# Joint attention: VectorE scales the older job between the two heads' maxima

### What does this kernel compute?

```python
def diff_attention(q, k, v, lam, lam_init, subln_g):
    s = jnp.einsum('bqhid,bkhid->bhiqk', q, k) * (HEAD_DIM ** -0.5)
    p = jax.nn.softmax(s.astype(jnp.float32), axis=-1)
    attn = (p[:, :, 0] - lam * p[:, :, 1]).astype(v.dtype)
    o = jnp.einsum('bhqk,bkhe->bqhe', attn, v)
    ...

def gqa_attention(q, k, v):
    ...
    s = jnp.einsum('bqgrd,bkgd->bgrqk', q, k) * (HEAD_DIM ** -0.5)
    p = jax.nn.softmax(s.astype(jnp.float32), axis=-1).astype(v.dtype)
    o = jnp.einsum('bgrqk,bkgd->bqgrd', p, v)
    ...
```

### What does the change do?

Within a step VectorE takes the maximum of the first head, then the reciprocal and the first scaling of the older job, then the maximum of the second head, and then what is left of the older job. The instructions, their shapes and the other engines' programs are the same. In jobs 0 to 15 the first scaling is that of the second softmax (L2230), and what is left is the combination (L2233); in jobs 16 to 31 each scaling is one head's.

```diff
+            def maximum(j, b):
+
+                dve.wait_ge(a_s, 2 * j + b + 1)
+                sums = banks[:, 2 + 2 * b:4 + 2 * b, :].rearrange("p a t -> p (a t)")[:, 0:NK]
+                dve.tensor_reduce(B2["nm"][:, j % 2, b:b + 1], sums, AX.X, ALU.max, negate=True).then_inc(a_max, 1)
+
             for j in range(ATT_JOBS + 1):
+                i = j - 1
+                e, r = B4["e"][:, i % 3], B2["r"][:, i % 2, :]
                 if j < ATT_JOBS:
                     if j > 1:
                         dve.wait_ge(a_exp, 2 * j - 2)
-                    for b in range(2):
-                        dve.wait_ge(a_s, 2 * j + b + 1)
-                        sums = banks[:, 2 + 2 * b:4 + 2 * b, :].rearrange("p a t -> p (a t)")[:, 0:NK]
-                        dve.tensor_reduce(B2["nm"][:, j % 2, b:b + 1], sums, AX.X, ALU.max, negate=True)\
-                           .then_inc(a_max, 1)
+                    maximum(j, 0)
+                if j:
+                    dve.wait_ge(a_exp, 2 * i + 2)
+                    landed(dve.reciprocal(r, B2["sum"][:, i % 2, :]))
+                    if i < 16:
+                        landed(dve.tensor_scalar(e[:, 1, :], e[:, 1, :], r[:, 1:2], lc[:, 3:4], ALU.mult, ALU.mult))
+                    else:
+                        dve.tensor_scalar(e[:, 0, :], e[:, 0, :], r[:, 0:1], None, ALU.mult).then_inc(a_p, 1)
+                if j < ATT_JOBS:
+                    maximum(j, 1)
                     if j == 0:
                         copy_values(4)
                 if j:
-                    i = j - 1
-                    dve.wait_ge(a_exp, 2 * i + 2)
-                    e, r = B4["e"][:, i % 3], B2["r"][:, i % 2, :]
-                    landed(dve.reciprocal(r, B2["sum"][:, i % 2, :]))
                     if i < 16:
-                        landed(dve.tensor_scalar(e[:, 1, :], e[:, 1, :], r[:, 1:2], lc[:, 3:4], ALU.mult, ALU.mult))
                         if i > 1:
                             dve.wait_ge(a_t, i - 1)
                         dve.scalar_tensor_tensor(B4["comb"][:, i % 2, :], e[:, 0, :], r[:, 0:1], e[:, 1, :],
                                                  ALU.mult, ALU.add).then_inc(a_p, 1)
                     else:
-                        for b in range(2):
-                            dve.tensor_scalar(e[:, b, :], e[:, b, :], r[:, b:b + 1], None, ALU.mult).then_inc(a_p, 1)
+                        dve.tensor_scalar(e[:, 1, :], e[:, 1, :], r[:, 1:2], None, ALU.mult).then_inc(a_p, 1)
...
```

### What does the profiler show before the change?

One profiled execution on the slowest core, in us unless ns is written; L12 is line 12 of the kernel. 1 busy time (PEld: TensorE's weight loads), 2 busy tenths in 40 slices (PEclk: granted clock), 3 DMA queues, 4 the chain that ended last, 5 costly groups with the idle time before them and its releaser, 6 DMA issues.

```text
span 2634.3 us, 37918 instructions
## 1 busy us (share of the span) xinstructions
PE 2558.3 (97%) x13134; PEld 2105.2 (80%) x13134; DVE 1591.4 (60%) x2459; ACT 1048.6 (40%) x1662; POOL 258.2 (10%) x187
## 2 busy tenths in 40 slices
PE   7999999999999999999989999999999999999997
PEld 6887788888787878888878776788888888888886
DVE  6763665556668866555665786555555665644445
ACT  5333532223348853222353266553223422523333
POOL 2320100000220010000030100310000401300002
PEclk9999999999999999999999999999999999999999
DMA  3221334444320023444432100234444243322222
GB/s 133 72 86 56 115 138 150 143 150 138 141 80 25 26 101 139 150 140 150 142 126 74 41 1 1 80 112 143 144 143 144 92 145 114 104 103 96 96 96 80
DMA packets 79338, 277.48 MB, mean 105 GB/s; under 512 B 8448, under 2 KB 11904, under 8 KB 78720
## 3 DMA queue, kind: packets, MB, share of 16 engines
q1 hardware_dynamic: 58560, 205.55, 22.4%
q10 hardware_dynamic: 20672, 70.51, 7.7%
HBM read 273.92 MB, written 2.10 MB: 105 GB/s over the span
## 4 chain that ended last, share of the span: by engine, by line
PE 78%; DVE 6%; ACT 2%; issue 1%; DMA 1%; POOL 0%; DVEq 0%; ACTq 0%; SPq 0%
PE banks L2362 64%; PE banks L2931 2%; PE banks L2406 2%; PE banks L2767 2%; DVE w_lo L1396 1%; PE banks L2805 1%; PE banks L2873 1%; PE banks L2782 1%; DMA w_raw<-weights 1%; PE banks L2885 1%; PE banks L2902 1%; ACT w_hi L679 0%; DVE norm_y L2072 0%; DVE more_w_lo L1402 0%; PE banks L2800 0%
## 5 line engine op out<-in xcount | busy, mean ns | idle before, releaser
L679 ACT ACTIVATE w_hi<-w_raw 128x1024 fp32r<-128x1024 f32 x367 | 386.5, 1053 | 632.0 <-PE banks L2362 517.2
L2362 PE MATMUL banks<-h_hi,w_hi 128*128 128x512 f32 x1600 | 627.8, 392 | 1.4 <-DVE w_lo L1396 1.0
L2362 PE MATMUL banks<-h_hi,w_lo 128*128 128x512 f32 x1600 | 622.9, 389 | 0.0
L2362 PE MATMUL banks<-h_lo,w_hi 128*128 128x512 f32 x1600 | 622.7, 389 | 0.0
L1396 DVE TENSOR_TENSOR w_lo<-w_raw,w_hi 128x1024 fp32r<-128x1024 f32 x367 | 481.6, 1312 | 103.8 <-ACT w_hi L679 87.9
L2362 PE MATMUL banks<-g_hi,w_hi 128*128 128x512 f32 (+1 forms) x1108 | 427.0, 385 | 9.4 <-DVE w_lo L1396 8.3
L2362 PE MATMUL banks<-g_lo,w_hi 128*128 128x512 f32 (+1 forms) x1108 | 422.8, 382 | 0.0
L2362 PE MATMUL banks<-g_hi,w_lo 128*128 128x512 f32 (+1 forms) x1108 | 422.8, 382 | 0.0
L2362 PEld LDWEIGHTS banks<-h_hi,w_hi 128*128 128x128 f32 x1600 | 300.4, 188 | 67.4 <-issue 2.8
L2362 PEld LDWEIGHTS banks<-h_lo,w_hi 128*128 128x128 f32 x1600 | 300.4, 188 | 62.9 <-issue 1.7
L2362 PEld LDWEIGHTS banks<-h_hi,w_lo 128*128 128x128 f32 x1600 | 300.4, 188 | 62.9
(11 more groups left out here) (405 smaller groups left out, 3301.6 us busy)
## 6 DMA issues: line engine op xcount, KB each, us to landing
w_raw<-weights SPq DMA_DIRECT2D x384, 512.0 KB, 3.2
ada_raw<-ada ACTq DMA_DIRECT2D x112, 512.0 KB, 3.2
nsa_bias<-nsa_bias ACTq DMA_DIRECT2D x6, 512.0 KB, 3.7
x<-x SPq DMA_DIRECT2D x4, 512.0 KB, 7.0
out<-x SPq DMA_DIRECT2D x8, 256.0 KB, 2.1
mix_cum<-ret_tab ACTq DMA_DIRECT2D x1, 1024.0 KB, 4.8
rows_c<-c_rows ACTq DMA_DIRECT2D x1, 1024.0 KB, 5.6
nsa_w<-cmp_w ACTq DMA_DIRECT2D x1, 1024.0 KB, 6.2
```

The source lines that it names most:

```text
L679: act.activation(w_hi[s][:], w_raw[s][:], ACT.Copy).then_inc(w_hi_done, 1)
L2362: mm = pe.matmul(bank, w[s][:, k, :], m[:, k, :], start=(n == 0 and a == 0), stop=(n == kts - 1 and a == 2))
```

### How long did it take before?

| | us |
|---|---|
| median of 3 runs | 2641.78 (2638.95 to 2645.93) |
| the profiled execution's own time | 2636.15 |
| span in the profile | 2634.3 |
| TensorE busy over the span | 2558.3 (97%) |
| VectorE busy | 1591.4 (60%) |
| ScalarE busy | 1048.6 (40%) |
| TensorE busy from 1497 to 1560 us (jobs 0 to 15) | 59.84 of 63.00 |
| TensorE busy from 1562 to 1639 us (jobs 16 to 31) | 76.09 of 77.00 |

### Faster or slower?

Run time stayed within half a per cent, up by 0.37%.

| | before | after |
|---|---|---|
| median of 17 runs each, us | 2640.78 (2634.94 to 2645.93) | 2650.75 (2645.21 to 2655.89) |
| ratio, 95% interval | | 1.0037 (1.003 to 1.0044) |
| span in the first profile, us | 2634.3 | 2653.2 |

The change costs 0.37%, about 10 us. The two first profiles stand further apart than that, 18.9 us, and only part of it lies in the attention loop: 148.47 us before, 158.31 after, from the first scores to the last sums of the heads. The rest lies in code that is the same in both: in the profiles of this study the loop began anywhere between 1497 and 1503 us. So what follows compares stretches of the loop, and not spans.

The account below looks back on a forecast made before the run. TensorE was taken to bound the attention loop, in jobs 0 to 15 together with a two-step loop over the second head's scores, maximum and exponential. 7.6 us plus 0.4 for later jobs made 8.0, so 2649.5 us, range 2643 to 2655.

Parts of the forecast that it names:

- The size of a step's loss: Jobs 0 to 15: second exponential ends 0.90 us later, so two steps take up to 0.90 us more, 0.45 a step.
- Seventeen steps: Attention loop before the steps with two transposes: about 17 steps lose 0.45 us each, 7.6 us.
- The later jobs: Jobs 16 to 31: the delayed second maximum would end by 1606.17, still just in time; 0.4 us allowed in all.
- The other side: Second exponential has slack in short steps, or alternation evens out: most delay absorbed, about 2643 us; chance of same 0.46.

### Why was the prediction right?

The forecast was 2649.5 us, 8 us slower; measured were 2650.75, 10 us slower (ratio 1.0037, 1.003 to 1.0044).

**Main cause.** VectorE's maximum of the second head was put behind the reciprocal and the first scaling of the older job. In the first 16 jobs that maximum lies on a loop: the second head's scores in PSUM, their maximum, their exponential, and only then that head's scores of the next job, in the same banks (a step is one job's turn of the attention loop, from one start of its scores to the next, counted from 0). On TensorE the transposes and products of older jobs stand behind those scores. In every other step the scores took 2.91 us instead of 2.20, and what stands behind them began that much later. Two steps took 8.29 us before and 9.11 after. With the new order only in steps 4 to 17, those steps took 63.74 us against 58.03, and the kernel 2646.38 us (ratio 1.0023, 1.0014 to 1.0032). With the same instructions ahead of both maxima in those steps, where VectorE had idled, the ratio was 1.0002 (0.9992 to 1.0011): it is not the mixing that costs, but the delay of that one maximum.

**The size of a step's loss: 0.45 us forecast, 0.41 measured.** The prediction took the full 0.90 us of reciprocal and scaling as the loop's delay, shared by two steps. Before the change the second exponential ended 4.62 us after the first weights of its step's scores (1529.21 to 1533.83), with the change 5.42 us after them (1532.23 to 1537.65), 0.80 later. About 0.1 of the 0.90 had been slack: before, the second maximum was ready shortly before ScalarE had finished the first exponential. That the delay is halved per step was right, since the steps alternate: a short step lets the next one run into the bank, and a long one gives its scores room.

**Seventeen steps: right in number, but three of them are of another kind.** The prediction gave the same loss to all of the 17 steps before those with two transposes. Fourteen of them gave 5.7 us (14 x 0.41). The forecast had 14 x 0.45 = 6.3 us for them. At the start, steps 1 to 3, it had 3 x 0.45 = 1.35 us, and the runs show 2.2 to 2.6. With few jobs in flight TensorE has nothing to do while it waits for the bank: it was busy 2.37 of 3.60 us in step 0 and 2.44 of 3.72 in step 1, and then, in step 2, its granted clock fell to the lower of its two levels, 1.2 GHz. That it did in seven of eight profiles, under either order; but with the old order it stayed there for 6.8 to 6.9 us of steps 2 and 3, with the new one for 10.2 to 10.3. How much of the 2.2 to 2.6 us is the clock's and how much the wait itself, no run separates. The prediction had no term for the clock, since the only profile of before that it had, at 15.63 us for these four steps, was the one without the fall; a second profile of the same kernel took 17.46. With the new order in steps 1 to 3 only the kernel took 2643.68 us (ratio 1.0014, 1.0005 to 1.0023).

The Trainium skill, on the page TensorE: Matmul & The Clock Gate, in the section What's actually happening, says that the gate sets TensorE's clock by how busy it has been recently, at 1.2 or 2.4 GHz. The profiles agree: the clock fell after the two steps in which TensorE was busy 66% of the time, and through steps 4 to 17, where its record has hardly a gap, it was at 1.00 in both kernels. No run here shows why one profile of the kernel before, with the same two steps, had no fall.

**The later jobs: 0.4 us allowed, none found.** The prediction read the second maximum of jobs 16 to 31 as still just in time after the delay. From step 18 to the end of the loop the two profiles of the changed kernel took 74.6 and 74.7 us, against 74.8 and 75.2 in those of the kernel before. In the changed kernel a second maximum ends at 1612.07, and ScalarE takes its exponential only at 1612.30, since a copy and the first exponential stand ahead of it.

**The other side,** that the alternating steps absorb most of the delay, didn't come. Beyond the 0.1 us there is no slack for it: the loop sets the mean of two steps, 4.15 us a step before the change, while a short step held all of its TensorE work in 3.94. That the mean follows the delay shows with the combination (1.02 us of VectorE work that joins the two softmaxes) put between the maxima as well: at full clock a pair took 10.03 us, 1.74 more than before the change.

**The sum, and the luck in it.** 5.7 us from the loop and 2.2 to 2.6 from the start make 7.9 to 8.3 us by the traces; the whole attention loop took 150.68 us in the profile of before that has the fall of the clock, and 158.31 and 158.45 in those of the changed kernel, 7.6 to 7.8 more. The forecast was 7.6 us and 0.4 for the later jobs. That it comes so close is partly luck: it had 0.6 us too much for the 14 steps and 0.4 for the later jobs, and 0.8 to 1.3 too little for the start, where it had no term for the clock. The measured interval (0.30 to 0.44% of 2640.78) is 7.9 to 11.6 us, so the traces account for its lower end, and about 2 us of the measured 10 stay open. The two profiles with the fall, one of each kernel, differ by another 2.0 us outside the loop (spans 2637.9 and 2647.7 us), in code that is the same; that this belongs to the change isn't shown. Some of the rest may be executions of before without the fall at the start (15.63 against 17.46 us), if the old order has more of those; with five profiles of that order in the start, one of them without it, and three of the new, all with it, that stays open. The granted clocks of the whole runs don't settle it: worked out as 2 x (1 - clock) x span, the lower level being half speed, they give a mean of 53 us at the lower clock in 27 runs of the kernel before and 59 in 17 of the changed one, 6 more with an error of about 3, where the profiles have 3.4 more with the fall in both and 10.2 against the one without.

### What carries over to other kernels?

When work is moved ahead of an instruction, ask whose buffer that instruction's consumer gives back: here one maximum's delay came out at TensorE as a bank that was late, two engines further on. A wait that shows only in every other step can be a loop over two steps, as here; half of a delay put into it was the price of one step. Idle time of an engine is of use only where it stands: the same 0.9 us of VectorE work cost 0.41 us a step between the two maxima and at most 0.05 ahead of both (58.73 against 58.03 us for 14 steps).

### What did the runs show of the hardware?

A delay in front of TensorE can go with two losses, the wait and a lower clock. With the scaling and the combination both ahead of the second maximum the loop itself explains 12.2 us of steps 4 to 17 (14 x 10.03 / 2 = 70.2 against 58.03), but 21.9 were lost: from 1523 to 1566 us the mean granted clock was 0.76, after a stretch in which TensorE had been busy 5.47 of 6.35 us. It came back by itself: from 1566 to 1596 us it was 1.00, with TensorE busy 26.99 of 30.10 us, so much the same waits stand on either side, and what brought the clock down in the one and not in the other isn't shown. With the delay of the change itself (0.8 us) TensorE's record showed 0 and 0.24 us of idle time in steps 4 to 17 of two profiles, and the clock stayed at 1.00.

Executions of one kernel differ in this too: the first four steps of the kernel before took 15.63 us in one profile and 17.46 in another, with the same instructions. The two profiles taken first would have put 9.8 us on the attention loop (148.47 against 158.31); with the clock's fall in both it is 7.6 to 7.8 (150.68 against 158.31 and 158.45).
